# Three raw panels and three high parts, with the low part written over the raw panel

### Which function is being tuned?

```python
        h = rmsnorm_2(x, norm_g[i])
        z = h @ w_in[i]
...
        up = jnp.einsum('bsnw,nwd->bsnd', branches, w_up[i])
        gates = jax.nn.sigmoid(merge.reshape(B, S, N_BRANCH, D))
        x = x + jnp.sum(gates * up, axis=2) @ w_out[i]
```

### What does the change do?

The raw buffers go from two to three, and so do the high buffers. The separate low buffers go: a panel's low part is written in place over its raw panel. The space is the same, six panels. A raw buffer is now free only after the panel's last product. The number of high buffers also sets how many panels ahead `take_panel` may put a `cut` in the plan (`taken[0] + NHIGH - 2`), and the number of raw buffers where the small inputs stand in SyncE's order (`n == NSLOT`).

```diff
-NSLOT = 2
-NHIGH = 2
+NSLOT = 3
+NHIGH = 3
...
+        raw_at = nc.sbuf_base
         slots = Ring([Bank(sbuf(f"weights{i}", [P, CELLS])) for i in range(NSLOT)])
+        assert nc.sbuf_base == raw_at + NSLOT * CELLS * 4
+        low_of = {id(b): nc.alloc_sbuf_tensor_at(f"weights_lo{i}", [P, CELLS], F32R, offset=raw_at + i * CELLS * 4)
+                  for i, b in enumerate(slots.items)}
         slot_sems = Ring([sem(f"weights_in{i}") for i in range(NSLOT)])
-        halves = Ring([Bank([sbuf(f"weights_{x}{i}", [P, CELLS], F32R) for x in ("hi", "lo")]) for i in range(NHIGH)])
+        halves = Ring([Bank(sbuf(f"weights_hi{i}", [P, CELLS], F32R)) for i in range(NHIGH)])
...
             p["half"] = halves.take()
             p["hi"], p["lo"] = (x[:, 0:p["chunks"] * p["cols"]].rearrange("p (c n) -> p c n", n=p["cols"])
-                                for x in p["half"].ap)
+                                for x in (p["half"].ap, low_of[id(p["slot"])]))
             item("cut", panel=p, free=p["half"].waits())
...
                 item("low", panel=p)
-                p["slot"].free = [("low", p["n"])]
...
         def used(p, event):
-            if p["whole"]:
-                p["slot"].free = [event]
-            else:
+            p["slot"].free = [event]
+            if not p["whole"]:
                 p["half"].free = [event]
```

### What did one profiled run look like?

How to read it: one execution, slowest core, us unless ns; L and a number is a source line. 1 busy time by engine, 2 the same in 40 slices (tenths; PEclk the granted TensorE clock), 3 DMA queues, 4 the chain that set the end, 5 groups by cost and what they waited for, 6 DMA issues and landing times.

```text
span 2203.3 us, 32721 instructions
## 1 busy us (share of the span) xinstructions
PE 1887.7 (86%) x12756; PEld 1712.5 (78%) x12756; DVE 1223.6 (56%) x1951; ACT 1102.6 (50%) x2107; POOL 231.6 (11%) x215
## 2 busy tenths in 40 slices
PE   5888789988797787899889998898878899799877
PEld 4867679777697786688689898797867889788876
DVE  3653583555557674356443556665644366566654
ACT  3664463455547534446532236787352123778534
POOL 0111020000100020011110110111001020112000
PEclk8976799988898998699887889999987788899988
DMA  4411577644243312052153333333335243333331
GB/s 135 131 39 29 93 120 131 100 71 84 77 134 96 96 59 77 20 115 96 39 135 105 74 96 115 96 96 97 134 100 111 92 110 98 96 96 112 118 120 58
DMA packets 253940, 209.38 MB, mean 95 GB/s; under 512 B 68590, under 2 KB 246465, under 8 KB 253658
## 3 DMA queue, kind: packets, MB, share of 16 engines
q1 hardware_dynamic: 245514, 203.07, 35.2%
q10 hardware_dynamic: 8272, 4.23, 1.1%
HBM read 206.23 MB, written 1.05 MB: 94 GB/s over the span
## 4 chain that ended last, share of the span: by engine, by line
PE 59%; DVE 18%; ACT 15%; issue 3%; DMA 3%; POOL 1%; ACTq 0%; DVEq 0%; SPq 0%; POOLq 0%
PE psum L1421 57%; DVE weights_lo L1616 7%; ACT weights_hi L2063 5%; ACT squares L2118 2%; PE psum L1483 1%; DMA weights<-in_b_w_in 1%; DVE split_tmp L1637 1%; ACT sigmoid_tmp L2050 1%; ACT sigmoid_tmp L2052 1%; ACT sigmoid_tmp L2048 1%; DVE arena L2009 1%; ACT normed_hi L2087 1%; DVE sigmoid_tmp L1623 1%; DVE arena L1627 1%; ACT arena L2130 1%
## 5 line engine op out<-in xcount | busy, mean ns | idle before, releaser
L1421 PE MATMUL psum<-normed_hi,weights_hi 128*128 128x256 f32 (+1 forms) x2672 | 848.7, 318 | 160.9 <-DVE weights_lo L1616 44.5
L1421 PE MATMUL psum<-normed_lo,weights_hi 128*128 128x256 f32 (+1 forms) x2672 | 805.1, 301 | 0.0
L1421 PE MATMUL psum<-normed_hi,weights_lo 128*128 128x256 f32 (+1 forms) x2672 | 803.7, 301 | 0.0
L1421 PEld LDWEIGHTS psum<-normed_hi,weights_hi 128*128 128x128 f32 x2672 | 552.1, 207 | 199.0 <-DVE weights_lo L1616 48.9
L1616 DVE TENSOR_TENSOR weights_lo<-weights,weights_hi 128x2048 fp32r<-128x2048 f32 (+4 forms) x195 | 438.1, 2247 | 216.7 <-ACT weights_hi L2063 212.1
L1421 PEld LDWEIGHTS psum<-normed_lo,weights_hi 128*128 128x128 f32 x2672 | 555.4, 208 | 2.6
L1421 PEld LDWEIGHTS psum<-normed_hi,weights_lo 128*128 128x128 f32 x2672 | 552.2, 207 | 0.0
L1421 PE MATMUL psum<-arena 128*64 128x128 f32 (+14 forms) x2096 | 354.8, 338 | 73.4 <-DVE weights_lo L1616 27.7
L2063 ACT CAST weights_hi<-weights 128x2048 fp32r<-128x2048 f32 (+4 forms) x195 | 358.4, 1838 | 117.2 <-PE psum L1421 84.7
L1421 PEld LDWEIGHTS psum<-arena 64*128 64x128 f32 (+8 forms) x2096 | 257.6, 195 | 156.5 <-issue 58.1
L1421 PE MATMUL psum<-weights_hi,normed_hi 128*128 128x256 f32 (+4 forms) x560 | 166.3, 297 | 3.2 <-DVE weights_lo L1616 3.2
(11 more groups left out here) (233 smaller groups left out, 1886.4 us busy)
## 6 DMA issues: line engine op xcount, KB each, us to landing
weights<-in_w_in SPq DMA_DIRECT2D x60, 1024.0 KB, 5.3
weights<-in_b_w_in SPq DMA_DIRECT2D x32, 1024.0 KB, 9.3
weights<-in_c_w_in SPq DMA_DIRECT2D x16, 1024.0 KB, 5.5
weights<-in_a_w_in SPq DMA_DIRECT2D x12, 1024.0 KB, 5.1
weights<-in_w_up SPq DMA_DIRECT2D x12, 1024.0 KB, 5.0
weights<-in_a_w_in SPq DMA_DIRECT2D x32, 256.0 KB, 4.5
weights<-in_a_w_out SPq DMA_DIRECT2D x8, 1024.0 KB, 5.1
weights<-in_b_w_out SPq DMA_DIRECT2D x8, 1024.0 KB, 5.0
```

What stands on the lines that cost most here:

```text
L1421: return nc.tensor.matmul(out, lhsT, rhs, start=start, stop=stop, skip_group_check=True)
```

### How fast was the old version?

| | |
|---|---|
| time, median of 3 runs | 2197.8 us (2183.38 to 2202.22) |
| the profiled execution: time, span | 2205.07 us, 2203.3 us |
| TensorE matmuls (PE) busy | 1887.7 us, 86% |
| VectorE (DVE) busy | 1223.6 us, 56% |
| ScalarE (ACT) busy | 1102.6 us, 50% |
| granted TensorE clock, mean | 0.868 |
| read from HBM | 206.23 MB |

### What did the forecast say?

The prediction took TensorE to bound the kernel, with most of a panel's work hidden behind its product: 2197.8 us less 55 us of low-part waits plus 20 us for late loads gave 2163 us, range 2100 to 2235.

### What happened to the run time?

The edit cost 14.2% of the run time.

The changed kernel takes 2509.95 us (median of 4 runs, 2504.21 to 2513.82) against 2200.01 us for the kernel before on the same chip: a ratio of 1.1416, 95% interval 1.1374 to 1.1458. It is 310 us slower.

What follows compares the result with a forecast made beforehand.

Steps and rivals of the forecast that it cites:

- a product of 14.7 us: On TensorE, a 256-column panel's 48 matmuls at about 0.307 us each, taken to hide most of its preparation.
- 9.4 to 13.4 us for load, cut and low part: Time into a product at which a panel's load, cut and low part were expected to end, late but mostly before needed.
- allowance of 20 us: Estimated charge for later loads holding ScalarE and VectorE at cuts, mostly in the second layer and beside attention: 20 us.
- the 19.3 us that the prediction named: ScalarE's waits for DMA before the change, which the prediction gave as 19.3 us in all.
- the strongest way to slower: In-order ScalarE and VectorE, held by 195 cuts, delay TensorE's chains: half a microsecond net each, 2295 us; slower by over 1%: 0.22.
- The 55 us expected back: Gain at TensorE's waits for low parts, 75.4 us in 23 waits, with low parts ready up to two panels ahead.
- the 84.7 us that ScalarE stood at cuts for a product: 25 waits of the next panel's cut for the product holding the other high buffer, said to cause TensorE's low-part waits.

### Why was the prediction wrong?

The prediction was 2163 us, faster by over 1%; the time is 2509.95 us. The main cause: a raw panel's buffer is now held until a product ends, so its next load is issued when ScalarE already stands at that panel's cut, and ScalarE and VectorE, which work in order, stand still for the load with all their other work behind it. ScalarE is idle 591.5 us ahead of its cuts, 117.2 us before the change. With nothing changed but the cut put one panel ahead instead of two, the kernel took 2201.95 us (0.9993 of the kernel before on the same chip), so this accounts for the whole loss; with nothing changed in the kernel before but the raw panel released after the product, it took 2556.95 us.

- **The step that failed: a product of 14.7 us behind which load, cut and low part would hide.** It multiplied 48 matmuls by the mean duration of one, 0.307 us. That duration is no interval: matmuls overlap. The page of before says so, since its three largest groups of matmuls alone add up to 2457.5 us, more than the 1887.7 us in which TensorE was busy; 1887.7 us over 12756 matmuls is 0.148 us each, 7.1 us for 48. The timeline of the kernel before shows the intervals, and its chain a run of 568 matmuls in 69.92 us, 0.123 us each:

```profile
331.77 0.28 PE L1421 MATMUL psum<-weights_hi,normed_lo 128*128 128x256 f32 x1
331.89 0.28 PE L1421 MATMUL psum<-weights_lo,normed_hi 128*128 128x256 f32 x1
332.01 0.28 PE L1421 MATMUL psum<-weights_hi,normed_hi 128*128 128x256 f32 x1
...
331.54 69.92 PE psum L1421 x568
```

  Starts 0.12 us apart, each 0.28 us long, at a granted clock of 1.00 in this stretch: 48 matmuls are 5.9 us there. The prediction's own 9.4 to 13.4 us for load, cut and low part are then 1.6 to 2.3 products, not a part of one, and its allowance of 20 us falls. That the short product is why 20 us was too little is worked out from these figures; no run changes a product's length alone. What the runs show in place of the 20 us is ScalarE waiting 588.1 us for loads (27.2 us before; the 19.3 us that the prediction named are those of the second layer's input weights alone) and 310 us more time. The Trainium skill's page "TensorE: Matmul & The Clock Gate", section "Back-to-back issue gap", says that in a stream the spacing of matmuls is set by weight load and matmul together, pipelined, and gives about 81 ns at 128 columns and 131 ns at 512. The 0.12 us at 256 columns of this trace lie between the two.

- **Load, cut and low part held in order: the mechanism was named, at under a third of its size.** The prediction had it as the strongest way to slower, at half a microsecond net for each of 195 cuts, and charged 20 us for it in its sum. ScalarE's idle time ahead of the cuts rose by 474.3 us, 2.4 us for each, and the time by 310 us, 1.6 us for each. Of the two engines, VectorE's standing is about a third: with the low part alone put two products later the kernel took 2413.8 us. When half of each panel was left out of load, cut and low part in both kernels, they were 123.8 us apart instead of 310 us; that run shortens the loads, the cuts and the low parts together. The Trainium skill's page "PSUM — Partial Sum Buffer", section "Engine vs sequencer instructions", says that the queues of ScalarE and VectorE are strictly first in, first out. The traces agree: in the changed kernel a step of VectorE that needed only VectorE's own result of 1493.83 us ran at 1501.03 us, behind a low part that stood 4.87 us.

- **The 55 us expected back from TensorE's waits for low parts did not come.** With three raw panels, three high parts and the cut one panel ahead, where no cut waits for the product before, TensorE still waits 78.5 us for low parts (75.4 us before the change). Most of those waits were no matter of buffers. By the timeline of before, 13.89 us of the 75.4 are the first panel of all, and the page puts 27.7 us down to matmuls that read no panel and were released at a point of VectorE's order at which a low part came last:

```profile
L1421 PE MATMUL psum<-arena 128*64 128x128 f32 (+14 forms) x2096 | 354.8, 338 | 73.4 <-DVE weights_lo L1616 27.7
```

  At most 33.8 us were left to win at products. In the changed kernel this part did shrink: of its 98.8 us, 62.9 us stand at matmuls that read no panel, and 35.9 us at products, where it was 47.7 us before (the first panel included in both):

```profile
L1423 PE MATMUL psum<-arena 128*64 128x128 f32 (+14 forms) x2096 | 374.8, 353 | 175.3 <-DVE weights_lo L1618 62.9
```

  Whether the 84.7 us that ScalarE stood at cuts for a product cost time before the change isn't shown. With three raw panels, three high parts and the cut one panel ahead these waits are gone, but ScalarE waits 77.7 us for loads in their place.

- **TensorE's own clock took a part.** The same 12756 matmuls are busy for 1974.2 us in place of 1887.7 us; the mean granted clock fell from 0.868 to 0.823 while TensorE's idle share of the span rose from 14% to 21%. Of the 303.6 us between the two spans, 86.5 us are longer busy time and 217.1 us are idle time of TensorE. With the cut one panel ahead both came back (1870.3 us busy at 0.875).

- **The start was overlooked.** The number of raw panels also sets where the small inputs are issued; with three the first layer began 7.6 us later. Put back after the second panel, in the kernel with the cut one panel ahead, it gave 2189.15 us (ratio 0.9942).

What stays open: how a microsecond of ScalarE's standing turns into lost time. In the second layer, whose loads land in 9.2 us, ScalarE waited 170.3 us for loads and 91.5 us were lost. In the third it waited 42.2 us and 34.0 us were lost, in the fifth 151.6 us and 62.5 us. That is 0.5, 0.8 and 0.4 us lost for each microsecond. The second layer lost the most and ScalarE stood there the longest; why the share differs between layers no run shows, and the longer load alone doesn't give this order.

### What carries over to other kernels?

When an in-order engine takes a buffer's content up, count the time from the event that releases the buffer to the place of that instruction in the engine's order; if a load doesn't fit between, everything behind the instruction waits for it, however far ahead of its need it stands. Here the cuts went one panel deeper while each raw buffer was held longer, and the third raw buffer only made up for the holding: the distance was zero. And read the rate of a pipelined engine from the starts of its instructions or from busy time over count, never from the mean duration of one.

### What did the runs show of the hardware?

- A matmul of 128 by 128 on 256 columns has a record of 0.28 us and starts every 0.12 us at a granted clock of 1.00 (the level of 2.4 GHz), so that summed durations exceed busy time by far.
- Over the same matmuls the mean granted clock was lower in the kernels in which TensorE stood much more, but not in step with it: 0.902 in the kernel before with half of each panel left out (TensorE 89% busy), 0.875 with the cut one panel ahead (85%) and 0.823 in the changed kernel (79%), yet 0.832 with the raw panel released late (77%).
- A low part written over its own raw panel, input and output in one place, is as fast as one into a separate buffer: 2247 ns mean in the kernel before and with four raw panels, 2238 ns in the changed kernel.
